# 64 of 256 prompt tokens take their experts by gathered rows, and the dense expert tiles cover 192

## The diff under test

Tokens 192 to 255 leave the dense tiles and are handled as the samples are, with the samples among them: 72 passes of 128 gathered rows of u and 72 of v instead of 8 and 8. A pass takes from each of 32 tokens (8 samples) 4 (16) experts; the high and low rows are laid over the 128 partitions and a mask sums them by token. The input rows are staged in memory, xT gives its place to the two gather buffers (one for u, one for v) and is read back at value tile 60. 16 of the 72 products sit inside the search for the best experts, which now goes tokens 128 to 255, samples, tokens 0 to 127; the others sit beside later tiles. Dense tiles have 192 columns of tokens, the first 20 score tiles are plain float32 instead of the first 12, and 24 instead of 32 carry routing. A value tile has 40 matmuls of 512 columns: the 64 tokens of the second group have their high and low part side by side. Half of the one-hot tables are built by one instruction per four tokens. The loops are unrolled.

```diff
-N_FP = 12
+N_FP = 20
 U_USE, V_USE = 34, 50
+ND = 192
 STEP_TOKENS = 4
 BLOCK = 32
...
+HALF = N_V // 2
+OUT_A, OUT_B = ((4, 5), (4, 5)), ((0, 1), (2, 3))
+TURN_BANKS = ((0, 1, 0, 1), (0, 1, 6, 7))
 TOKEN_TILES = [(0, 128), (128, 128), (256, 8)]
+TOP_ORDER = (1, 2, 0)
...
+N_PICK = NT - ND
+N_PASS, BATCH = 72, 8
+N_BATCH = N_PASS // BATCH
+N_EARLY_DOT = 16
+GROUPS = ((0, 32, 0, 32), (32, 40, 64, 8), (40, 72, 32, 32))
+STAGED = (16 * 5, 16 * 8, 16 * 9)
+def spread(count, lo, hi):
+    return [lo + i * (hi - lo) // count for i in range(count)]
+DOT_AT = spread(12, N_FP, N_ROUTED) + spread(12, N_ROUTED, N_U) + spread(32, N_U, N_U + 48)
+DOT_AT = [-1] * N_EARLY_DOT + DOT_AT
+BATCH_AT = [13, N_FP] + [DOT_AT[BATCH * b + BATCH - 1] + 1 for b in range(2, N_BATCH)]
+VAL_AT = (spread(8, 14, 20) + spread(8, 22, 36) + spread(8, 37, 48) + spread(8, 52, 60) + spread(8, 65, 75)
+          + spread(8, 77, 87) + spread(8, 88, 98) + spread(8, 100, 110) + spread(8, 113, 121))
+GROUP_AT = (61, 76, 122)
+X_BACK_TILE = 60
+def gather_order():
+    early = [8 + 0.6 * c for c in range(8)] + [14.2 + 0.6 * c for c in range(8)]
+    dot = early + DOT_AT[N_EARLY_DOT:]
+    jobs = [(dot[c - 1] if c else 0, 0, c) for c in range(N_PASS)]
+    jobs += [(VAL_AT[c - 1] + 0.1 if c else 9, 1, c) for c in range(N_PASS)]
+    return [(kind, c) for _, kind, c in sorted(jobs)]
...
+            sp.wait_ge(S["x1_done"], 8)
+            sp.dma_start(x_scratch, xT[:]).then_inc(S["staged_out"], 16)
...
+            def load_gelu(g):
+                e = 4 * (g % HALF)
+                sp.dma_start(gbuf[:, g % 2], gelu_scratch[:, e:e + 4, :]).then_inc(S[f"acts_in{g % 2}"], 16)
+            def load_routing(g):
+                sp.dma_start(wbuf[:, g % 2], route_w[g % HALF].rearrange("p b n -> p (b n)")).then_inc(S[f"acts_in{g % 2}"], 16)
...
+            for v in range(N_V):
+                if v == 2:
+                    for b in range(2):
+                        sp.wait_ge(S[f"gelu_stored{b}"], 16 * (N_U // 2 + 1))
+                if v >= 2:
+                    sp.wait_ge(S["act_lo"], v - 1)
+                    load_gelu(v)
+                    load_routing(v)
+                load(v % 4, V_USE + v // 4, I["w_peer_v"][v])
+                if v == X_BACK_TILE:
+                    sp.wait_ge(S["v_mm"], N_PASS)
+                    sp.wait_ge(S["u_dot"], N_PASS)
+                    sp.dma_start(xT[:], x_scratch).then_inc(S["x_again"], 16)
...
+            def take_choice(lo, hi):
+                pool.dma_start(eidx[:, lo:hi], e_scratch[:, lo:hi]).then_inc(S["staged_in"], 16)
+                pool.dma_start(wsel[:, lo:hi], s_scratch[:, lo:hi]).then_inc(S["staged_in"], 16)
+            def take_rows(g):
+                _, _, row, count = GROUPS[g]
+                src = h_rows[row:row + count, :]
+                pool.dma_start(hpick[:], bass.AP(src.tensor, src.offset, [[0, P // count], [D, count], [1, D]])).then_inc(S["staged_in"], 16)
+            def gather(dst, rows, c, done):
+                pool.indirect_dma_start(dst, None, I[rows], bass.IndirectOffsetOnAxis(ap=eidx[:, c:c + 1], axis=0)
+                                        ).then_inc(done, 16)
+            pool.wait_ge(S["staged_out"], 16 * 6)
+            take_choice(0, 32)
+            take_choice(40, 72)
+            take_rows(0)
+            pool.wait_ge(S["staged_in"], STAGED[0])
+            for kind, c in gather_order():
+                if kind == 0:
+                    if c:
+                        pool.wait_ge(S["u_dot"], c)
+                    if c == 32:
+                        pool.wait_ge(S["staged_out"], 16 * 8)
+                        take_choice(32, 40)
+                        take_rows(1)
+                        pool.wait_ge(S["staged_in"], STAGED[1])
+                    if c == 40:
+                        take_rows(2)
+                    gather(ubuf, "u_rows", c, S["u_in"])
                 else:
-                    pool.wait_ge(S["gather_mm"], b - 1)
-                gather("v_rows", b)
+                    if c:
+                        pool.wait_ge(S["v_mm"], c)
+                    gather(vbuf, "v_rows", c, S["v_in"])
...
+            def value_pass(c):
+                g = [c < end for _, end, _, _ in GROUPS].index(True)
+                first, end, _, _ = GROUPS[g]
+                if c % BATCH == 0:
+                    pe.wait_ge(S["u_weight"], 2 * (c // BATCH) + 2)
+                if c == first and g:
+                    pe.wait_ge(S["group_act"], 2 * g - 1)
+                pe.wait_ge(S["v_in"], 16 * (c + 1))
+                for q in range(4):
+                    mm = pe.matmul(bank[7][32 * q:32 * q + 32, :], padded[:, c // BATCH % 2, c % BATCH, :], vbuf[:, 512 * q:512 * q + 512],
+                                   start=(c == first), stop=(c == end - 1), tile_position=(0, 32 * q))
+                mm.then_inc(S["v_mm"], 1)
+            def turn_group(g):
+                count = GROUPS[g][3]
+                pe.wait_ge(S["group_act"], 2 * g + 1)
+                for d in range(KT):
+                    q = d // 4
+                    mm = pe.matmul(bank[6][:, count * d:count * d + count], group_sum[:, d % 4 * P:d % 4 * P + P],
+                                   ident[:, 32 * q:32 * q + count], start=True, stop=True)
+                mm.then_inc(S["group_turned"], 1)
+            def gathered_work(tile):
+                for c in range(N_PASS):
+                    if VAL_AT[c] == tile:
+                        value_pass(c)
+                for g in range(3):
+                    if GROUP_AT[g] == tile:
...
+            def early_scores(n):
+                s, b = n % 4, n % 2 * 2
+                pe.wait_ge(slot_full[s], 16 * (U_USE + n // 4 + 1 - PAGED[s]))
+                pe.wait_ge(S["gelu_early"], n + 1)
                 for j in range(2):
+                    if j:
+                        gathered_work(n)
                     for k in range(KT):
-                        mm = pe.matmul(bank[b + j][:, 0:SEQ], slot_kt(s)[:, k, j * P:(j + 1) * P], hT[:, k, 0:SEQ],
+                        mm = pe.matmul(bank[b + j][:, 0:ND], slot_kt(s)[:, k, j * P:(j + 1) * P], hT[:, k, 0:ND],
                                        start=(k == 0), stop=(k == KT - 1))
                 mm.then_inc(slot_used[s], 1)
...
-                        for a in range(3):
-                            scores(a)
-                        pe.wait_ge(S["scores_in"], 3)
-                turn(n)
+            for n in range(N_FP):
+                early_scores(n)
+                if n == 0:
+                    pe.wait_ge(S["keys_in"], 16)
+                    for m in range(3):
+                        scores(m)
+                    turn_rows()
+                if n == 5:
...
+            def expert_scores(n):
+                s, part = n % 4, n % 2
...
+                                if n == N_FP:
+                                    pe.wait_ge(S["o_split"], k // 4 + 9)
+                            if i < N_BLOCK and place in STEP_PLACES[r]:
+                                m = BLOCK_STEPS * i + 2 * r + STEP_PLACES[r].index(place)
+                                route(m, m % 2)
                         c = slice(j * P, (j + 1) * P)
-                        pe.matmul(out, top[:, k, c], h2_both[:, :, k, 0:SEQ], start=k == 0, stop=False)
-                        mm = pe.matmul(out[:, SEQ:2 * SEQ], rest[:, k, c], h2_hi[:, k, 0:SEQ], start=False, stop=k == KT - 1)
+                        pe.matmul(out[:, 0:2 * ND], top[:, k, c], h2_both[:, :, k, 0:ND], start=k == 0, stop=False)
+                        mm = pe.matmul(out[:, ND:2 * ND], rest[:, k, c], h2_hi[:, k, 0:ND], start=False, stop=k == KT - 1)
                 mm.then_inc(slot_used[s], 1)
...
+            def expert_values(v):
+                s, a, half = v % 4, v % 2, v // HALF
                 top, rest = (ap.rearrange("p (j n) -> p j n", j=4) for ap in (w_hi[:, a], w_lo[:, s]))
                 x = acts[:, a]
                 pe.wait_ge(S["act_lo"], v + 1)
+                first, last = v % HALF == 0, v % HALF == HALF - 1
+                def tokens_a(j):
+                    if first and j == 0:
+                        if half:
+                            pe.wait_ge(S["tok_act"], 1)
+                            pe.wait_ge(S["tok_dve"], 1)
+                        else:
+                            pe.wait_ge(S["route_free"], BLOCK_STEPS * N_BLOCK + 2)
+                    begin, end = first and j == 0, last and j == 3
+                    for c in range(2):
+                        out, cols = bank[OUT_A[half][c]], slice(512 * c, 512 * c + 512)
+                        pe.matmul(out, x[:, j, 0:P], top[:, j, cols], start=begin, stop=False)
+                        pe.matmul(out, x[:, j, 0:P], rest[:, j, cols], start=False, stop=False)
+                        mm = pe.matmul(out, x[:, j, 2 * P:3 * P], top[:, j, cols], start=False, stop=end)
+                        if end and (half or c):
```

(181 more changed lines are left out.)

562 lines of the change are left out of this document (223 added, 339 removed).

## What the kernel has to compute

```python
def _peer(h, P):
    ...
    half = PEER_DKEY // 2

    def block(xb):
        qh = jnp.einsum('td,hdk->thk', xb, P['w_peer_q'])
        s1 = jnp.einsum('thk,hnk->thn', qh[..., :half], P['w_peer_keys'][:, 0])
        s2 = jnp.einsum('thk,hnk->thn', qh[..., half:], P['w_peer_keys'][:, 1])
        v1, i1 = lax.top_k(s1, PEER_TOPK)
        v2, i2 = lax.top_k(s2, PEER_TOPK)
        cand = (v1[..., :, None] + v2[..., None, :]).reshape(TB, PEER_HEADS, PEER_TOPK * PEER_TOPK)
        cidx = (i1[..., :, None] * PEER_NKEYS + i2[..., None, :]).reshape(TB, PEER_HEADS, PEER_TOPK * PEER_TOPK)
        best, sel = lax.top_k(cand, PEER_TOPK)
        eidx = jnp.take_along_axis(cidx, sel, axis=-1)
        wts = jax.nn.softmax(best.astype(F32), axis=-1)
        act = jax.nn.gelu(jnp.einsum('thkd,td->thk', P['w_peer_u'][eidx], xb))
        return jnp.einsum('thk,thkd->td', wts * act, P['w_peer_v'][eidx])
...
def _layer(x, c, past, P):
    ...
    x = x + gt1 * jnp.einsum('btd,de->bte', mixed, P['w_out'])

    h2 = _rmsnorm(x, P['norm2_w']) * (1.0 + sc2) + sh2
    x = x + gt2 * _peer(h2, P)
```

## The kernel as it stood

| | |
|---|---|
| time, median of 3 runs | 3094.49 us (3081.84 to 3096.18) |
| span of the profiled execution (3094.49 us by the clock of the runs) | 3094.4 us |
| TensorE busy | 2875.9 us, 93% |
| VectorE busy | 1734.7 us, 56% |
| ScalarE busy | 990.1 us, 32% |
| moved by DMA | 707.42 MB, mean 229 GB/s |
| chain that ended last | TensorE 80%, VectorE 9%, DMA 4% |

### One profiled run, no edit

How to read it: one execution, slowest core, us unless ns; L and a number is a source line. 1 busy time by engine, 2 the same in 40 slices (tenths; PEclk the granted TensorE clock), 3 DMA queues, 4 the chain that set the end, 5 groups by cost and what they waited for, 6 DMA issues and landing times.

```text
span 3094.4 us, 43200 instructions
## 1 busy us (share of the span) xinstructions
PE 2875.9 (93%) x16836; PEld 2444.4 (79%) x16836; DVE 1734.7 (56%) x2826; ACT 990.1 (32%) x1298; POOL 18.7 (1%) x21
## 2 busy tenths in 40 slices
PE   6999997887688698998999999999999999999998
PEld 3687776666576596998988888888888888888887
DVE  1365665315423533655289877776655666666665
ACT  1001014213120333333311455555333444444443
POOL 0000000000000000000000000000010000000000
PEclk9999998998796799999999999999999999999999
DMA  9877555563110678453444465656986878878884
GB/s 403 335 273 242 212 230 159 162 209 148 62 55 34 244 291 360 168 197 131 156 157 168 183 235 207 234 207 263 369 328 231 297 288 291 293 282 291 290 291 169
DMA packets 192824, 707.42 MB, mean 229 GB/s; under 512 B 21943, under 2 KB 137271, under 8 KB 156087
## 3 DMA queue, kind: packets, MB, share of 16 engines
q1 hardware_dynamic: 181030, 671.96, 58.4%
q10 hardware_dynamic: 9360, 16.85, 1.4%
q0 software_dynamic: 2304, 16.78, 1.4%
HBM read 662.82 MB, written 51.09 MB: 231 GB/s over the span
## 4 chain that ended last, share of the span: by engine, by line
PE 80%; DVE 9%; DMA 4%; SPq 4%; issue 2%; ACT 1%; DVEq 0%; ACTq 0%
PE psum L1117 13%; PE psum L1168 8%; PE psum L1167 8%; PE psum L1166 7%; PE psum L1118 6%; PE psum L1076 5%; PE psum L573 5%; PE psum L963 5%; PE psum L964 4%; PE psum L965 4%; DMA ring<-in_w_ada 2%; DVE xT L1680 2%; PE psum L1097 2%; DVE CK L1681 2%; PE psum L552 2%
## 5 line engine op out<-in xcount | busy, mean ns | idle before, releaser
L2178 DVE TENSOR_TENSOR w_lo<-ring,w_hi 128x1024 fp32r<-128x1024 f32 x464 | 545.1, 1220 | 196.0 <-ACT w_hi L1546 196.0
L1117 PE MATMUL psum<-h_both,w_hi 128*128 128x512 f32 x1664 | 593.1, 399 | 1.2 <-DVE h_both L2194 1.2
L1118 PE MATMUL psum<-h_both,w_lo 128*128 128x256 f32 x1664 | 466.0, 280 | 0.0
L1546 ACT ACTIVATE w_hi<-ring 128x1024 fp32r<-128x1024 f32 x464 | 451.8, 1045 | 32.5 <-ACT CK L1533 32.4
L1166 PE MATMUL psum<-w_hi,acts 128*128 128x512 f32 x1024 | 398.4, 389 | 0.0
L1168 PE MATMUL psum<-w_hi,acts 128*128 128x512 f32 x1024 | 398.4, 389 | 0.0
L1167 PE MATMUL psum<-w_lo,acts 128*128 128x512 f32 x1024 | 398.3, 389 | 0.0
L573 PE MATMUL psum<-hT,ring 128*128 128x264 f32 x1600 | 375.2, 396 | 6.5 <-DVE xT L1945 6.5
L1117 PEld LDWEIGHTS psum<-h_both,w_hi 128*128 128x128 f32 x1664 | 312.7, 188 | 79.4 <-issue 7.9
L573 PEld LDWEIGHTS psum<-hT,ring 128*128 128x128 f32 x1600 | 310.1, 195 | 67.3 <-DVE xT L1945 6.7
L1118 PEld LDWEIGHTS psum<-h_both,w_lo 128*128 128x128 f32 x1664 | 313.0, 188 | 0.0
(11 more groups left out here) (428 smaller groups left out, 3921.1 us busy)
## 6 DMA issues: line engine op xcount, KB each, us to landing
ring<-in_w_peer_u SPq DMA_DIRECT2D x64, 2048.0 KB, 8.1
ring<-in_w_peer_v SPq DMA_DIRECT2D x64, 2048.0 KB, 7.6
ring<-in_w_ada SPq DMA_DIRECT2D x48, 2048.0 KB, 12.6
ring<-in_w_in SPq DMA_DIRECT2D x42, 2048.0 KB, 8.5
arena<-gelu_scratch SPq DMA_DIRECT2D x64, 512.0 KB, 8.4
arena<-route_w SPq DMA_DIRECT2D x64, 512.0 KB, 9.4
ring<-in_cache_cmp SPq DMA_DIRECT2D x64, 256.0 KB, 3.5
ring<-in_cache_slc SPq DMA_DIRECT2D x128, 128.0 KB, 2.2
```

The costliest lines, as they stand in the source:

```text
L1117: pe.matmul(out, top[:, k, c], h2_both[:, :, k, 0:SEQ], start=k == 0, stop=False)
L1118: mm = pe.matmul(out[:, SEQ:2 * SEQ], rest[:, k, c], h2_hi[:, k, 0:SEQ], start=False, stop=k == KT - 1)
L1546: act.activation(w_hi[:, s % 2, cols], ring[:, s, cols], ACT.Copy).then_inc(S["expert_hi"], 1)
L2178: dve.tensor_tensor(w_lo[:, s, cols], ring[:, s, cols], w_hi[:, s % 2, cols], ALU.subtract).then_inc(S["expert_lo"], 1)
```

## Expected

TensorE was taken to set the pace, with DMA holding the value tiles: early 285, routed tiles 276, other score tiles 198, value tiles 533 + 154, end 15 make 1,461 us instead of 1,534; forecast 3010 us, range 2910 to 3125.

## Timing with the edit

New time over old: 1.0525, so slower.

The changed kernel takes 3251.84 us (3242.69 to 3265.18, four runs) against 3095.34 us before: 1.0525 times the time, 95% interval 1.049 to 1.0561. This was the longest of the four, so that a difference between stages of two traces can come out some 13 us larger than the difference of the medians.

What follows compares the result with a forecast made beforehand.

Steps and rivals of the forecast that it cites:

- TensorE's dense work falls, and TensorE alone needs about 1,310 us: From 1560 us on: smaller value, score and early tiles plus the value passes need about 1,310 of the present 1,534 us.
- Value passes are 76 us of work: On TensorE: the 72 passes over gathered values take 76 us, priced from 8.5 us for the eight of before.
- The early stage takes 285 us because of the products in the search: Plain score tiles: 16 products in VectorE's top-16 work, each awaiting its gather, end the choice near 285 us, against 190 before.
- The split score tiles take 474 us: Score tiles after the early stage: 276 us for routed tiles and 198 us for the other score tiles.
- The value tiles are held to 11 us by DMA, 702 us with the end: Value stage: gathers beside tile loads would need 440 GB/s, so 48 tiles run at about 11 us, no faster than before.
- The way to slower was a 192-column matmul at 0.3 us: Split score tiles: 0.3 instead of 0.1 us for 1,408 matmuls adds 280 us, time about 3,290 us; slower overall had 0.13.

## Review

### Why the prediction was wrong

The prediction was 3010 us, faster with a chance of 0.80, range 2910 to 3125. The kernel took 3251.8 us, 5% slower than before.

**The main cause.** TensorE waits, in program order and in the middle of its dense tiles, for gathered value rows that are issued too late. Each of the 72 value passes needs its own 1 MB gather; there is one buffer, so a gather can only be issued when the pass before is done, and GpSimd issues it from one list behind the gather for VectorE's next product, which must wait until VectorE is done. It then takes 9 us at the median to land, and up to 23.9 us, while most passes stand 10 to 23 us apart. With the passes made to read a constant and wait for nothing, and all bytes still moved, the time fell from 3251.8 to 3087.9 us. With real data, a second buffer in the value stage alone gave 3173.9 us (that stage 802 to 710 us), and issuing the value gather first where both fall on one tile gave 3164.8 us. The bytes have a share in it through the landing time: with 1 KB instead of 8 KB per gathered row, and all waits kept, the kernel took 3090.8 us. In the value stage 74 of the 93 us of these waits passed with a DMA share of 0.96 or more, as the loads of dense tiles ran beside the gather. The second part of the cause is the early stage, that of the plain score tiles: 16 products inside VectorE's search, each behind a gather, hold up the search and with it the tiles; without them the early stage took 261 instead of 343 us and the kernel 3187.3 us.

**How the time adds up.** From the first score tile on, the changed kernel takes 1,728 us, 267 us more than the 1,461 us that the prediction added up: 58 in the early stage (343 against 285), 108 in the split score tiles (582 against 474) and 100 in the value tiles with the end (802 against 702). A kernel with the same dense tiles and nothing gathered takes 1,275 us. The 453 us between them are 275 us of idle TensorE (286 against 11), 100 us of value passes, and the rest, 78 us, is other TensorE work taking longer (1,442 busy us against 1,264, less the passes). Of the 100 us, 24 are extra too: when they waited for nothing, the same passes took 76.3 us. These two extras are the clock, as far as the traces show: the 384-column matmuls of the split score tiles, for one, have the same median of 360 ns in both kernels and a mean of 371 ns against 363. In the value stage, after a wait of 12.4 us, matmuls of 512 columns started 0.43 us apart until 5.4 us after its end and then 0.23 us apart, the granted clock being at 1.2 and then 2.4 GHz; over the stages it was 0.85, 0.91 and 0.91, against 0.98, 1.00 and 1.00 with nothing gathered. That an idle TensorE falls to half its clock and comes back after a stretch of work is also what the Trainium skill says, in "TensorE: Matmul & The Clock Gate", Part 1; this trace agrees with it.

**Step by step.**

- *TensorE's dense work falls, and TensorE alone needs about 1,310 us.* Right in kind, and some 40 us too low. With nothing gathered the kernel took 1,275 us, to which come the passes, 76 us by the prediction. A split score step of 384 and 192 columns took 0.28 us, not the 0.25 us from the slope of the longer matmuls, which makes 9.0 instead of 8.3 us a tile.
- *Value passes are 76 us of work.* This is the step that failed, in what it left out: the work was right (76.3 us when nothing had to be waited for), but TensorE also waited 187 us in front of the passes for their rows, which the sum had at nothing. The step priced the passes as busy time and asked for the waits of VectorE's products, but not for those of TensorE. The profile before could not show them in size: with 8 passes, two buffers and both gathers well spread, TensorE never waited in front of a pass. What could be read there was the 7 to 12.6 us from issue to landing. Set against one buffer and a spacing of one to two tiles of some 9 us, it says that a gather issued after a pass, or after something later, can miss the next one.
- *The early stage takes 285 us because of the products in the search.* The mechanism was right, the size was not: 343 us. The first product waited 74.9 us, 37.5 us of it the spreading of the token rows over the partitions, which the sum left out; without the products and their gathers the stage took 261 us.
- *The split score tiles take 474 us.* They took 582, with a DMA share of 0.77. With the passes waiting for nothing they took 513, so 69 us of the 108 are those waits. The other 39 us were not taken apart.
- *The value tiles are held to 11 us by DMA, 702 us with the end.* They took 802 us with a mean DMA share of 0.82, so the engines' full rate was not what set the pace over the whole stage, though they were full during most of the waits. With TensorE not waiting for value rows the stage took 700 us, close to the forecast, and in its middle the DMA engines were full at 410 GB/s. With an eighth of the gathered bytes and the waits left in, it took 701 us, at a share of 0.73. No run took away both, so how much each still holds there is open.
- *The way to slower was a 192-column matmul at 0.3 us.* It did not come: these matmuls take 0.09 us each, in line with their columns. The time did end on the slower side, by a way that the prediction had not named.

A gather's time to landing does not fall in proportion to its bytes: with an eighth of them its median was still 5.1 us for the value rows and 6.5 us for the rows of the products, after 9.3 and 8.9 us. So the small rows did not bring the kernel near the 2813.8 us that it takes with nothing gathered. The Trainium skill gives, in "DMA: Bandwidth & Descriptors", in the section on the anatomy of a DMA from GpSimd, a fit of 2.0 us plus the bytes at 436 GB/s; by this fit, an estimate, 1 MB would take 4.4 us and 128 KB 2.3 us. The fastest of the 1 MB gathers here took 5.4 us, and the medians of 9.0 us for 1 MB and 5.1 and 6.5 us for 128 KB, with the tiles' own loads on the same engines, are above it; the measurement decides.

What stays open: whether the early stage can be had cheaply in another way, why spreading the 32 token rows takes 22.9 and 37.5 us where the 8 sample rows take 10.8, and whether any placing of the gathers would bring the kernel below the one before. The best of the kernels with all the work done was still 1.0229 times its time; the second buffer and the order of issue were not tried together.

### What to carry to other kernels

When work is moved to gathers, price three things on the in-order engine that consumes them: the work, the time from issue to landing against the distance to the next use, and what the issuing queue has to wait for before it comes to this transfer. A single buffer means that this whole round trip must fit between two uses; if it does not, the engine that bounds the kernel pays the rest, and pays again in a lower clock after each stall. An issuing list shared by two consumers ties the faster one to the slower, so the transfer that the bounding engine waits for should not stand behind a wait for another engine: changing that order alone was worth 87 us here. And read the DMA share in the waits themselves, not only as a mean over the stage.

### What the runs showed of the hardware that was not expected

A gather of 128 rows of 1 KB landed in 5.1 to 6.5 us at the median and one of 8 KB rows in about 9 us, so eight times the bytes cost less than twice the time, in kernels that load 2 MB tiles beside them. Spreading 32 token rows of 8 KB over 128 partitions, 1 MB as well, took 37.5 and 22.9 us, and the same 1 MB from 8 rows 10.8 us. A mean DMA share of 0.82 over a stage was made of stretches at 1.0 while TensorE waited and of 0.4 just after it went on.
